# Moving VectorE's low weight parts behind the small stages of half a product

## The chip, the cores and the metric

The kernel runs on one core of a Trainium2 chip. The metric is device time in microseconds (us), the median of repeated runs; smaller is better. The engines are TensorE (PE, matmul; PEld is its weight load), VectorE (DVE), ScalarE (ACT), GpSimd (POOL) and the DMA queues, of which SP's brings in the weights. Each engine works through its own list of instructions in order; between engines the program waits on semaphores.

## The reference

The kernel computes two blocks of two transformer layers each on 256 tokens of 1024 features, in float32. In the first block (here layers 0 and 1) a layer mixes differential attention, a gated MLP over chunks and a convolution, and then runs a feed-forward part whose gate has a convolution of three taps; layer 0 carries 256 latent and 256 context tokens, layer 1 takes the context only as keys and values. In the second block (layers 2 and 3) three kinds of attention heads are gated and summed:

```
def diff_attn(q, k, v, lam):                       # layers 0, 1
    p = softmax(q k^T * B_QK_DIM ** -0.5);  a = p[:, :, 0] - lam * p[:, :, 1]
def hybrid_mixer(h, ...):                          # layers 2, 3
    o_a = dsa_attention(qa, ka, va, qi, ki, wi)    # 6 heads, the 64 best keys of an indexer
    o_b = chunk_band_attention(...)                # 5 heads, with a table of relative positions
    o_c = forgetting_attention(...)                # 5 heads, with a decay and a causal mask
    gates = sigmoid(gate_logits)                   # 3 x 1024 columns of the projection
    y = gates0 * (o_a @ w_branch[:384]) + gates1 * (o_b @ ...) + gates2 * (o_c @ ...)
    return y @ w_out
```

Every layer is modulated by vectors that a product of a condition vector with a large matrix gives (`w_mod`, `ada_w`).

## The kernel before

Activations stand transposed, features on the 128 partitions and tokens along the free axis, and stay in SBUF from start to end. The weights (some 350 MB read in all) stream through a ring of four buffers, `ring`. To keep float32's accuracy, a weight matrix `w` is split into a high part, a rounded copy that ACT makes (`hi`, L1053), and a low part, `w - hi`, that VectorE makes in place in the ring (`lo`, L1389). The activations are split alike. A product of 128 columns is then, for each of its eight k tiles, three matmuls: high by high (L817), high by low (L818), low by high (L819). The products with the branch matrices (L860) and those of the attention take the plain values.

There are 490 such splits. While TensorE works on product s, ACT and VectorE make the parts of product s + 2 (`AHEAD = 2`); three buffers hold high parts (`HIS = 3`), so the high part of s + 2 waits until TensorE is through with product s − 1. The table `SPLITS_AT[gi]` says which splits are issued at product `gi`.

One order of stages, written out by `stage_order()`, serves all engines: every engine walks through the same list and issues its own share of each stage, if it has one. Between the products the small stages are woven in. Every product has two halves of four k tiles; after each half the order takes a "beat", one step from each task under way: what follows from the last product (`after`), a longer task beside the products (`beside`: convolution taps, attention, indexer, heads), and in the first block the rows of modulation (`steady`):

```
def product(self, key, then=()):
    for part in range(2):
        self.order.append(("product", GI[key], part))
        self.beat()
```

Five stages matter below.

- Heads of layers 2 and 3. They run beside the 24 products of the gate logits (`ga`); 32 items (16 heads by two blocks of queries), one in each beat, in the order b, c, a. An item's scores are made by TensorE (L1013); VectorE scales and masks them (L1810, or L1802 and L1806 in c), takes their maximum (L1812, L1814); ACT takes the exponential and its sum (L1328); one beat later VectorE divides (L1820, L1822); one beat after that TensorE transposes (L1020); then it multiplies with the values (L1030). In a beat VectorE first divides for the item before and then scores the next one.
- Attention of layers 0 and 1 has the same form: maxima L1608 and L1610, exponential L1209, mixing of the two softmaxes L1618 to L1623, transposes L955, sums with the values L965, and their copy out by VectorE, L1627.
- Branch products of layers 2 and 3: four pairs of halves in plain float32 (L860); VectorE multiplies each sum with its gate (L1832), adds the three (L1836) and makes the low part (L1838). That drains TensorE's banks. Here the splits that are issued belong to the products that follow, `out`.
- Down products of layer 0: two phases of 16 products. In the beats stand the residual (L1658) and rows of modulation (L1413), four in three products, each a multiplication of a row of 1024 weights that POOL's DMA brings (L1866) into one of two buffers.
- Feed-forward of layer 1: gate and value products in turns, with the rotary tables of layers 2 and 3 (`tables`, L1697 to L1720) ahead of the first ones.

On ACT and on VectorE a split stands in the stage `product`, ahead of the beat that follows the first half:

```
def product(gi, part):
    for t in SPLITS_AT[gi] if part == 0 else ():
        split(t)
```

Of the kernel before, what the change touches and what calls it, by code (L numbers as in the profile page):

```python
# [207 lines left out]
def split_plan():  # L208


    out, done, begun = [], AHEAD, 0
    for grp in GROUPS:
        begun += grp.split >= 0
        now = []
        while done < min(begun + AHEAD, len(SPLITS)) and GROUPS[SPLITS[done]].chunk < grp.chunk + RING:
            now.append(done)
            done += 1
        out.append(now)
    return out


SPLITS_AT = split_plan()
# [1150 lines left out]
def vector_program(nc, prog, m, order):  # L1373
# [10 lines left out]
    def split(t):  # L1384

        grp = GROUPS[SPLITS[t]]
        plain, rounded = m.weights(grp)
        q.wait_ge(*at("hi", t))
        tt(rounded, plain, m.high(grp).bitcast(F32), ALU.subtract).then_inc(*lows.inc("lo", t))  # L1389
# [2 lines left out]
        q.wait_ge(*at("inputs"))  # L1392

    def product(gi, part):
        for t in SPLITS_AT[gi] if part == 0 else ():
            split(t)

    def mods0():
# [425 lines left out]
    def branch_out(layer, c, i):  # L1824
# [9 lines left out]
        for b in (1, 2):  # L1834
# [4 lines left out]
            *made.inc("y_low", layer, j))  # L1839

    stages = dict(start=start, product=product, mod=mod, norm=norm, final=final, lam=lam, conv_in=conv_in, tap=tap,
                  conv_centre=conv_centre, conv_root=conv_root, conv_norm=conv_norm, qk_root=qk_root, qk_norm=qk_norm,
                  qk_out=qk_out, vg_norm=vg_norm,
# [282 lines left out]
```

## Time and profile before

| what | value |
|---|---|
| time, median of 3 runs | 2289.73 us (2285.88 to 2290.07) |
| the profiled execution | 2293.07 us, span 2291.8 us |
| mean granted clock of TensorE | 0.941 |
| PE busy | 2023.2 us (88%) |
| DVE busy | 1524.9 us (67%) |
| ACT busy | 901.2 us (39%) |
| POOL busy | 276.4 us (12%) |
| read from HBM | 351.24 MB, 154 GB/s |

The span is what the trace covers; 1.27 us of the execution's time lie around it. Busy time counts an engine's own instructions, and an engine that is not busy waits for another engine, for a transfer or for nothing that shows. Stages of the span, roughly: layer 0 up to 820 us (attention 172 to 300, down products 545 to 611 and 740 to 817), layer 1 up to 1240 (attention 900 to 980, feed-forward from 1030), layer 2 up to 1760 (heads 1370 to 1480, branch products 1498 to 1543), layer 3 to the end (heads 1890 to 2000, branch products 2016 to 2062).

### The profile page before, as it was taken

The page shows a single profiled execution, that of the slowest core. Times are in us where ns is not written, and L with a number is a line of the kernel's source. Part 1 is how long each engine was busy: PE and PEld are TensorE (multiplying, and loading weights), DVE is VectorE, ACT ScalarE, POOL GpSimd, SP SyncE. Part 2 cuts the span into 40 slices and gives each one's busy share as a digit, 9 for nine tenths or more (in the row PEclk, how much of TensorE's full clock was granted, in tenths as well). Part 3 has the DMA queues.
Part 4 walks back from the last instruction along what each step waited for, and adds up shares of the span by engine and source line. Part 5 has one row for each costly group of instructions (what it writes and reads, how often), then busy time and mean ns, then how long its engine had stood idle before and what let it go on. Part 6 is the DMA issues. An engine that isn't in the chain of part 4 may idle for free.

```text
span 2291.8 us, 30749 instructions
## 1 busy us (share of the span) xinstructions
PE 2023.2 (88%) x12376; PEld 1758.0 (77%) x12376; DVE 1524.9 (67%) x2742; ACT 901.2 (39%) x1513; POOL 276.4 (12%) x343
## 2 busy tenths in 40 slices
PE   4887658799999979768999998999999998899998
PEld 4775537587788668568999886768999886768998
DVE  3697768976687678788866475546456476546445
ACT  2323432332133143434454444524444444524443
POOL 0020000122122102011210110001210110000220
PEclk9999868899999979879999999999999999999999
DMA  8232113346765734155654332234554342234543
GB/s 321 70 133 93 63 52 134 129 176 217 261 234 206 259 141 157 64 205 203 244 182 176 134 138 74 84 127 161 184 186 175 134 147 83 71 122 159 187 167 133
DMA packets 70494, 354.29 MB, mean 155 GB/s; under 512 B 7504, under 2 KB 11984, under 8 KB 48080
## 3 DMA queue, kind: packets, MB, share of 16 engines
q1 hardware_dynamic: 43712, 255.32, 30.8%
q0 software_dynamic: 26640, 97.01, 11.8%
q8 instruction: 98, 1.61, 0.3%
q14 instruction: 44, 0.36, 0.0%
HBM read 351.24 MB, written 1.05 MB: 154 GB/s over the span
## 4 chain that ended last, share of the span: by engine, by line
PE 57%; DVE 28%; ACT 6%; DMA 5%; issue 3%; SPq 1%; POOL 0%; DVEq 0%; ACTq 0%
PE psum L817 15%; PE psum L819 15%; PE psum L818 15%; DVE sb_mod_scratch L1413 6%; DVE r_ring L1389 5%; DMA sb_modring<-w_modT 4%; PE psum L860 3%; ACT sb_hi L1053 3%; PE psum L844 3%; DVE sb_tmp L1509 2%; PE psum L766 1%; DVE sb_tmp L1454 1%; ACT sb_tmp L1328 1%; PE psum L875 1%; DVE sb_cols L1608 1%
## 5 line engine op out<-in xcount | busy, mean ns | idle before, releaser
L817 PE MATMUL psum<-r_h_hi,sb_hi 128*128 128x256 f32 (+1 forms) x2608 | 833.3, 320 | 51.8 <-DVE r_h_lo L1446 24.8
L1389 DVE TENSOR_TENSOR r_ring<-sb_ring,sb_hi 128x1024 fp32r<-128x1024 f32 (+3 forms) x490 | 558.2, 1141 | 436.3 <-ACT sb_hi L1053 435.5
L819 PE MATMUL psum<-r_h_hi,r_ring 128*128 128x256 f32 (+1 forms) x2608 | 808.3, 310 | 0.0
L818 PE MATMUL psum<-r_h_lo,sb_hi 128*128 128x256 f32 (+1 forms) x2480 | 765.3, 309 | 0.0
L1053 ACT ACTIVATE sb_hi<-sb_ring 128x1024 fp32r<-128x1024 f32 (+3 forms) x490 | 477.6, 976 | 612.2 <-PE psum L819 554.6
L817 PEld LDWEIGHTS psum<-r_h_hi,sb_hi 128*128 128x128 f32 x2608 | 502.1, 193 | 124.8 <-issue 61.6
L819 PEld LDWEIGHTS psum<-r_h_hi,r_ring 128*128 128x128 f32 x2608 | 503.4, 193 | 26.0
L818 PEld LDWEIGHTS psum<-r_h_lo,sb_hi 128*128 128x128 f32 x2480 | 480.0, 194 | 21.8
L1413 DVE SCALAR_TENSOR_TENSOR sb_mod_scratch<-sb_modring,sb_crow 128x1024 f32<-128x1024 f32 x224 | 287.3, 1283 | 70.8 <-DMA sb_modring<-w_modT 56.6
L817 PE MATMUL psum<-r_arena,sb_hi 128*128 128x256 f32 (+1 forms) x704 | 221.1, 314 | 10.7 <-DVE r_ring L1389 10.5
L819 PE MATMUL psum<-r_arena,r_ring 128*128 128x256 f32 (+1 forms) x704 | 219.1, 311 | 0.0
L818 PE MATMUL psum<-r_arena,sb_hi 128*128 128x256 f32 (+1 forms) x704 | 219.1, 311 | 0.0
L1901 POOL TENSOR_TENSOR r_arena<-sb_tmp,r_arena 128x256 fp32r<-128x256 f32 (+1 forms) x88 | 122.9, 1396 | 688.3 <-ACT r_arena L1268 688.0
L1866 POOL DMA_DIRECT2D sb_modring<-w_modT x176 | 96.7, 549 | 894.8 <-DVE sb_mod_scratch L1413 769.3
L817 PEld LDWEIGHTS psum<-r_arena,sb_hi 128*128 128x128 f32 x704 | 133.4, 189 | 24.4 <-DVE r_ring L1389 16.9
L819 PEld LDWEIGHTS psum<-r_arena,r_ring 128*128 128x128 f32 x704 | 133.5, 190 | 8.3
L818 PEld LDWEIGHTS psum<-r_arena,sb_hi 128*128 128x128 f32 x704 | 133.6, 190 | 7.7
L860 PE MATMUL psum<-sb_mix,sb_ring 128*128 128x256 f32 (+1 forms) x288 | 84.7, 439 | 5.1 <-DVE sb_tmp L1832 5.1
L860 PEld LDWEIGHTS psum<-sb_mix,sb_ring 128*128 128x128 f32 (+1 forms) x288 | 54.6, 208 | 34.6 <-issue 19.9
L1261 ACT ACTIVATE sb_tmp<-sb_tmp 128x512 f32<-128x512 f32 (+1 forms) x44 | 23.1, 525 | 141.0 <-DVE sb_tmp L1680 141.0
L1509 DVE SCALAR_TENSOR_TENSOR sb_tmp<-sb_arena,sb_params,sb_tmp 128x512 f32<-128x512 f32 (+1 forms) x120 | 76.3, 678 | 0.0
L844 PE MATMUL psum<-sb_hi,r_h_hi 128*128 128x512 f32 (+4 forms) x208 | 57.6, 380 | 20.2 <-ACT sb_arena L1149 9.5
(246 smaller groups left out, 2079.8 us busy)
## 6 DMA issues: line engine op xcount, KB each, us to landing
sb_ring<-w_stream SPq DMA_DIRECT2D x174, 1024.0 KB, 4.8
sb_modring<-w_modT POOLq DMA_DIRECT2D x176, 512.0 KB, 4.1
sb_ring<-w_stream SPq DMA_DIRECT2D x64, 704.0 KB, 4.0
sb_arena<-w_mod SPq DMA_DIRECT2D x8, 512.0 KB, 13.0
sb_ring<-w_stream SPq DMA_DIRECT2D x4, 912.0 KB, 4.5
sb_ring<-w_stream SPq DMA_DIRECT2D x6, 512.0 KB, 3.6
sb_ring<-w_stream SPq DMA_DIRECT2D x4, 768.0 KB, 4.1
sb_ring<-w_stream SPq DMA_DIRECT2D x4, 640.0 KB, 3.8
```

The lines of the kernel that those rows point to most:

```text
L817: mm(m.now[:, 0:n], hi[:, k, :], z_hi, start=begin, stop=False)
L818: mm(m.now[:, 0:n], hi[:, k, :], z_lo, start=False, stop=False)
L819: i = mm(m.now[:, 0:n], lo[:, k, :], z_hi, start=False, stop=end)
L844: i = mm(m.token_banks[tt][:, 0:ncol], z[:, tt * P:(tt + 1) * P], w[:, k, 0:ncol], start=begin, stop=end)
L860: i = mm(bank[:, 0:T], w[r0:r1, k, part * P:(part + 1) * P], m.mix[r0:r1, k, 0:T], start=n == 0, stop=n == 2)
L1053: act(m.high(grp), m.weights(grp)[0], ACT.Copy).then_inc(*highs.inc("hi", t))
L1261: act(t, t, ACT.Silu).then_inc(*made.inc("act", layer, j))
L1389: tt(rounded, plain, m.high(grp).bitcast(F32), ALU.subtract).then_inc(*lows.inc("lo", t))
L1413: i = stt(m.mod_scratch[:], w[:, 0:D], 1.0, m.rows[min(vec, 1)][:], ALU.mult, ALU.mult, accum_out=m.mod(layer, which, k, vec % 2))
L1509: stt(y, a, m.p1("conv_w", 1, i * TAPS + d), y, ALU.mult, ALU.add).then_inc(*made.inc("tap", layer, d, i))
L1866: nc.gpsimd.dma_start(m.modring[n % 2][:], src).then_inc(*landed[n % 2].dma("mod_landed", n))
L1901: tt(lo, t, hi.bitcast(F32), ALU.subtract).then_inc(*made.inc("hid_low", layer, j))
```

## The change

VectorE issues the low parts of a product's table entry at its second half in place of its first. ACT's high parts stay at the first half.

```
@@ vector_program
     def product(gi, part):
-        for t in SPLITS_AT[gi] if part == 0 else ():
+        for t in SPLITS_AT[gi] if part == 1 else ():
             split(t)
```

The lists of TensorE, ACT, POOL and SP are the same before and after; VectorE's holds the same instructions in another order. Three places of it follow.

VectorE in the heads of layer 2, branch c, one gate product. `sb_cols0` to `sb_cols3` are the statistics of four items, `sb_hi` and `r_ring` the high and low parts of weights. Before:

```order
L1814 TENSOR_SCALAR sb_cols3<-sb_cols3 128x1
L1389 TENSOR_TENSOR r_ring2_51<-sb_ring2,sb_hi0 128x8x128
L1820 RECIPROCAL sb_cols3<-sb_cols3 128x1
L1822 TENSOR_SCALAR sb_tmp6<-sb_tmp6,sb_cols3 128x256
L1802 TENSOR_SCALAR sb_tmp5<-psum,sb_arena 128x128
L1806 TENSOR_TENSOR sb_tmp5<-sb_tmp5,sb_modring0 128x128
L1812 TENSOR_REDUCE sb_cols0<-sb_tmp5 128x1
L1814 TENSOR_SCALAR sb_cols0<-sb_cols0 128x1
L1820 RECIPROCAL sb_cols0<-sb_cols0 128x1
L1822 TENSOR_SCALAR sb_tmp5<-sb_tmp5,sb_cols0 128x128
```

and after:

```order
L1814 TENSOR_SCALAR sb_cols3<-sb_cols3 128x1
L1820 RECIPROCAL sb_cols3<-sb_cols3 128x1
L1822 TENSOR_SCALAR sb_tmp6<-sb_tmp6,sb_cols3 128x256
L1802 TENSOR_SCALAR sb_tmp5<-psum,sb_arena 128x128
L1806 TENSOR_TENSOR sb_tmp5<-sb_tmp5,sb_modring0 128x128
L1812 TENSOR_REDUCE sb_cols0<-sb_tmp5 128x1
L1814 TENSOR_SCALAR sb_cols0<-sb_cols0 128x1
L1389 TENSOR_TENSOR r_ring2_51<-sb_ring2,sb_hi0 128x8x128
L1820 RECIPROCAL sb_cols0<-sb_cols0 128x1
L1822 TENSOR_SCALAR sb_tmp5<-sb_tmp5,sb_cols0 128x128
```

The low part stood between the maximum of one item (`sb_cols3`) and its division; now it stands between the maximum and the division of the next (`sb_cols0`).

VectorE in the branch products of layer 2. `sb_tmp0` to `sb_tmp2` are the gated sums of one half, `r_h_lo` the low part of the result. Before:

```order
L1389 TENSOR_TENSOR r_ring2_51<-sb_ring2,sb_hi0 128x1024
L1832 TENSOR_TENSOR sb_tmp0<-psum,sb_arena 128x256 x2
L1832 TENSOR_TENSOR sb_tmp1<-psum,sb_arena 128x256
L1836 TENSOR_TENSOR sb_tmp0<-sb_tmp0 128x256
L1836 TENSOR_TENSOR sb_tmp0<-sb_tmp0,sb_tmp1 128x256
L1838 TENSOR_TENSOR r_h_lo_54<-sb_tmp0,r_h_hi_53 128x256
L1389 TENSOR_TENSOR r_ring3_52<-sb_ring3,sb_hi1 128x8x128
L1389 TENSOR_TENSOR r_ring3_52<-sb_ring3,sb_hi2 128x8x128
L1832 TENSOR_TENSOR sb_tmp1<-psum,sb_arena 128x256
L1832 TENSOR_TENSOR sb_tmp2<-psum,sb_arena 128x256 x2
L1836 TENSOR_TENSOR sb_tmp1<-sb_tmp1,sb_tmp2 128x256 x2
L1838 TENSOR_TENSOR r_h_lo_54<-sb_tmp1,r_h_hi_53 128x256
```

and after:

```order
L1832 TENSOR_TENSOR sb_tmp1<-psum,sb_arena 128x256
L1832 TENSOR_TENSOR sb_tmp2<-psum,sb_arena 128x256 x2
L1836 TENSOR_TENSOR sb_tmp1<-sb_tmp1,sb_tmp2 128x256 x2
L1838 TENSOR_TENSOR r_h_lo_54<-sb_tmp1,r_h_hi_53 128x256
L1389 TENSOR_TENSOR r_ring3_52<-sb_ring3,sb_hi1 128x8x128
L1389 TENSOR_TENSOR r_ring3_52<-sb_ring3,sb_hi2 128x8x128
L1832 TENSOR_TENSOR sb_tmp0<-psum,sb_arena 128x256 x2
L1832 TENSOR_TENSOR sb_tmp1<-psum,sb_arena 128x256
```

The pair of low parts (`sb_hi1`, `sb_hi2`) stood ahead of the second half's gating and now stands behind it.

VectorE in the first down phase of layer 0. `sb_modring0` and `sb_modring1` are the two buffers of rows of modulation. Before:

```order
L1389 TENSOR_TENSOR r_ring0_49<-sb_ring0,sb_hi0 128x768
L1658 SCALAR_TENSOR_TENSOR sb_x<-psum,sb_mods,sb_x 128x256 x2
L1413 SCALAR_TENSOR_TENSOR sb_mod_scratch,sb_mods<-sb_modring0,sb_crow0 128x1024
L1413 SCALAR_TENSOR_TENSOR sb_mod_scratch,sb_mods<-sb_modring1,sb_crow0 128x1024
L1421 TENSOR_TENSOR sb_mods<-sb_mods,sb_const 128x8
L1389 TENSOR_TENSOR r_ring0_49<-sb_ring0,sb_hi1 128x640
```

and after:

```order
L1658 SCALAR_TENSOR_TENSOR sb_x<-psum,sb_mods,sb_x 128x256 x2
L1413 SCALAR_TENSOR_TENSOR sb_mod_scratch,sb_mods<-sb_modring0,sb_crow0 128x1024
L1389 TENSOR_TENSOR r_ring0_49<-sb_ring0,sb_hi0 128x768
L1413 SCALAR_TENSOR_TENSOR sb_mod_scratch,sb_mods<-sb_modring1,sb_crow0 128x1024
L1421 TENSOR_TENSOR sb_mods<-sb_mods,sb_const 128x8
L1389 TENSOR_TENSOR r_ring0_49<-sb_ring0,sb_hi1 128x640
```

The first low part (768 columns) now stands behind the residual and one row of modulation; the second (640 columns) keeps its neighbours.

## Rows read from the trace of the kernel before

**Rows 1.** Waits of the whole run: waiting line, releaser, us in all, times, longest

```profile
DVE r_ring L1389 <- ACT sb_hi L1053: 435.5, 334, 6.5
...
PE psum L1020 <- DVE sb_tmp L1822: 34.4, 30, 2.1
...
PE psum L817 <- DVE r_ring L1389: 18.9, 14, 4.9
...
PE psum L955 <- DVE sb_tmp L1623: 14.4, 10, 3.5
```

**Rows 2.** Timeline of VectorE, heads of layer 2, branch c: start, duration, line, idle before

```profile
1409.18 1.23 DVE L1389 TENSOR_TENSOR r_ring<-sb_ring,sb_hi 128x1024 fp32r<-128x1024 f32 x1 [1.62 <-ACT sb_hi L1053]
...
1412.53 0.16 DVE L1820 RECIPROCAL sb_cols<-sb_cols 128x1 f32<-128x1 f32 x1 [0.56 <-ACT sb_tmp L1328]
...
1416.13 1.23 DVE L1389 TENSOR_TENSOR r_ring<-sb_ring,sb_hi 128x1024 fp32r<-128x1024 f32 x1 [1.62 <-ACT sb_hi L1053]
```

**Rows 3.** Timeline of VectorE, heads of layer 2, branches b and a

```profile
1443.39 1.22 DVE L1389 TENSOR_TENSOR r_ring<-sb_ring,sb_hi 128x1024 fp32r<-128x1024 f32 x1 [1.61 <-ACT sb_hi L1053]
...
1449.81 1.23 DVE L1389 TENSOR_TENSOR r_ring<-sb_ring,sb_hi 128x1024 fp32r<-128x1024 f32 x1 [1.61 <-ACT sb_hi L1053]
```

**Rows 4.** Timeline of TensorE, heads of layer 2

```profile
1371.03 0.33 PE L1020 MATMUL psum<-sb_const,sb_tmp 128*128 128x128 f32 x1 [1.96 <-DVE sb_tmp L1822]
...
1411.02 0.41 PE L1020 MATMUL psum<-sb_const,sb_tmp 128*128 128x128 f32 x2 [1.34 <-DVE sb_tmp L1822]
...
1464.51 0.41 PE L1020 MATMUL psum<-sb_const,sb_tmp 128*128 128x128 f32 x2 [0.85 <-DVE sb_tmp L1822]
```

**Rows 5.** Timeline of ACT, heads of layer 2, branch c

```profile
1408.11 1.04 ACT L1053 ACTIVATE sb_hi<-sb_ring 128x1024 fp32r<-128x1024 f32 x1
```

**Rows 6.** Waits from 1250 to 1500 us, heads of layer 2

```profile
PE psum L1020 <- DVE sb_tmp L1822: 16.0, 14, 2.0
```

**Rows 7.** Waits from 1770 to 2020 us, heads of layer 3

```profile
PE psum L1020 <- DVE sb_tmp L1822: 18.4, 16, 2.1
```

**Rows 8.** Busy time by stretch: us, PE, PEld, DVE, ACT, POOL, PEclk, DMA share, GB/s

```profile
1370.00:1390.00 20.00, 17.45 (x80) 13.95 (x81) 9.72 (x28) 8.84 (x25) 0.00 (x0) 0.66 0.19 73
1890.00:1900.00 10.00, 5.91 (x34) 4.76 (x33) 6.30 (x20) 3.56 (x11) 0.00 (x0) 0.91 0.19 77
1620.00:1670.00 50.00, 50.00 (x423) 50.00 (x422) 24.12 (x27) 23.40 (x34) 12.67 (x9) 1.00 0.52 185
```

**Rows 9.** Timeline of VectorE, branch products of layer 2

```profile
1513.56 2.36 DVE L1389 TENSOR_TENSOR r_ring<-sb_ring,sb_hi 128x1024 fp32r<-128x1024 f32 x2 [6.49 <-ACT sb_hi L1053]
```

**Rows 10.** Timeline of ACT, the same stretch

```profile
1512.47 2.00 ACT L1053 ACTIVATE sb_hi<-sb_ring 128x1024 fp32r<-128x1024 f32 x2 [5.86 <-DMA sb_ring<-w_stream]
```

**Rows 11.** Timeline of TensorE, the same stretch

```profile
1516.31 3.95 PE L860 MATMUL psum<-sb_mix,sb_ring 128*128 128x256 f32 x7 [2.56 <-DVE sb_tmp L1832]
```

**Rows 12.** The page's costliest groups: busy, mean ns, idle before, releaser

```profile
L1413 DVE SCALAR_TENSOR_TENSOR sb_mod_scratch<-sb_modring,sb_crow 128x1024 f32<-128x1024 f32 x224 | 287.3, 1283 | 70.8 <-DMA sb_modring<-w_modT 56.6
...
L860 PE MATMUL psum<-sb_mix,sb_ring 128*128 128x256 f32 (+1 forms) x288 | 84.7, 439 | 5.1 <-DVE sb_tmp L1832 5.1
```

**Rows 13.** Waits from 172 to 300 us, attention of layer 0

```profile
DVE r_ring L1389 <- ACT sb_hi L1053: 15.5, 7, 2.6
DVE sb_mix L1627 <- PE psum L965: 12.6, 4, 5.2
```

**Rows 14.** Waits from 900 to 980 us, attention of layer 1

```profile
DVE r_ring L1389 <- ACT sb_hi L1053: 10.1, 7, 2.6
```

**Rows 15.** Waits from 545 to 611 us, first down phase of layer 0

```profile
DVE sb_mod_scratch L1413 <- DMA sb_modring<-w_modT: 22.1, 12, 3.6
...
PE psum L817 <- DVE r_ring L1389: 5.0, 4, 3.4
```

**Rows 16.** Waits from 740 to 817 us, second down phase of layer 0

```profile
PE psum L817 <- DVE r_ring L1389: 5.4, 3, 2.8
```

**Rows 17.** Timeline of TensorE, feed-forward of layer 1

```profile
1048.57 0.58 PE L817 MATMUL psum<-r_h_hi,sb_hi 128*128 128x256 f32 x1 [4.94 <-DVE r_ring L1389]
```

More of the change, by code:

```diff
@@ L1394, in product @@
     def product(gi, part):
-        for t in SPLITS_AT[gi] if part == 0 else ():
+        for t in SPLITS_AT[gi] if part == 1 else ():
             split(t)
```

## The prediction

> **What bounds the kernel now.** I read the waits of the whole run first [rows 1]. VectorE waits 435.5 us in 334 pieces for the high part (the ACT copy, L1053) that its low part (L1389) subtracts. That is far the longest wait of VectorE, but VectorE is busy in 67% of the span and TensorE in 88%, so most of it costs nothing. What costs is what TensorE then waits for: 34.4 us in 30 pieces before L1020, the transposes of the attention heads of layers 2 and 3, for VectorE's normalising L1822; 14.4 us before L955, the same in layers 0 and 1; only 18.9 us for the low parts themselves (L817 behind L1389). The reader should see two opposite prices there: a low part that is late is cheap today, a low part that makes a head's small step late is dear.
>
> The timeline of VectorE in the heads says why [rows 2]. The low part starts at 1409.18 after a wait of 1.62 and the next at 1416.13, again after 1.62: one gate product (two halves, a head item in each) takes 6.95 us in branch c. Between them stands one more wait, 0.56 for the exponential (L1328). In branches b and a the product takes 6.42 (1443.39 to 1449.81) with the same 1.61 [rows 3]. TensorE stops once in each product, 1.34 in c, 0.85 in a [rows 4], so its own work is 6.95 − 1.34 = 5.6 and 6.42 − 0.85 = 5.6. VectorE's order is the longer loop, and the loop contains: exponential, then the high part (1.04 at 1408.11 [rows 5], without a gap behind the exponential on ACT's queue), then the low part, and only then the normalising that the exponential had already made possible.
>
> **The change part by part.** Only VectorE's order moves; the 490 low parts and all else are the same instructions.
>
> Heads of layers 2 and 3. Behind the change the 1.62 goes: after the second item's maximum VectorE comes to L1820 and waits 0.56 for its exponential, as the other item does now; while it normalises and scores the next item, ACT makes the high part, and the low part (1.23 at 1409.18) stands where the other 0.56 was and covers it. So one wait of 0.56 stays and 1.62 is saved: 6.95 − 1.62 = 5.33 in c and 6.42 − 1.61 = 4.81 in a and b. Both are under TensorE's 5.6, so TensorE becomes the bound, and its waits before L1020 go. They are 16.0 in layer 2 [rows 6] and 18.4 in layer 3 [rows 7], 34.4 in all: this is the ceiling, 0 the floor. I leave the first of each layer standing (1.96 at 1371.03 [rows 4], the same taken for layer 3; there the pipeline of heads fills, and the steady loop has not begun): 34.4 − 2 × 1.96 = 30.5. What is late next is TensorE itself; the low part is still issued one and a half products (8.4 us) before its use.
>
> TensorE's clock there. The granted clock is 0.66 of full over 1370:1390, 0.91 in 1890:1900, and 1.00 in 1620:1670 where TensorE is busy 50.00 of 50 [rows 8]; the two levels are 1.2 and 2.4 GHz, so 0.66 means that most of that stretch ran at the lower one. It begins with the first waits of the heads. If the waits go, 20 × 0.34 + 10 × 0.09 = 7.7 could come back; if the first ones stay, nothing. I take −3. The Trainium skill ("TensorE: Matmul & The Clock Gate", section "HAM oscillation — how this bites in real kernels") says that idle gaps between groups of matmuls put the array back to its lower clock and that the groups behind them pay for it. The trace agrees in direction (0.66 behind a gap of 1.96), but layer 3's heads, with as many waits [rows 7], begin at 0.91, so it does not say how much returns; by the Trainium skill's rule alone the term would be the whole 7.7.
>
> Branch products (once in layers 2 and 3). VectorE starts a pair of low parts at 1513.56 after 6.49, for a high part that waits 5.86 for the ring's DMA [rows 9, 10], and the gating of finished branch sums (L1832) stands behind the pair. TensorE, whose banks that gating drains, stops 2.56 at 1516.31 [rows 11]. The line has 5.1 of such waits in all [rows 12]. The change puts gating ahead of the pair; the sums it needs were done long before, so VectorE does it in the time in which it now waits. −5, floor 0; what comes next, the output products, needs that pair only after all branches.
>
> Attention of layers 0 and 1. VectorE waits 15.5 (7) for high parts in 172:300 [rows 13] and 10.1 (7) in 900:980 [rows 14]. On TensorE only the 14.4 of L955 [rows 1] can come back. Against it: the low part now sometimes fills the wait for the attention sums (L1627, 12.6 in 4 [rows 13]); where it stands behind that wait instead, it costs its 1.23. With four in layer 0 and as a guess one in layer 1 that is 5 × 1.23 = 6.2, so 14.4 − 6.2 = 8.2 at best, 6.2 lost at worst. I take −6, nearer the gain, because most of VectorE's waits for high parts (15.5 in 7, 2.2 each, in layer 0) are larger than 1.23.
>
> Down products of layer 0. Here the move can hurt. Between the halves stand rows of modulation (L1413), each waiting for its own DMA: 22.1 in 12 in 545:611, 1.84 each, and with 1.28 of its own work [rows 12] 3.1 [rows 15]. TensorE already waits 5.0 (4) there for low parts, and 5.4 (3) in 740:817 [rows 16]. Two of three low parts now stand one row later. At worst each of the seven waits grows by a row, 7 × 3.1 = 21.7. But a wait, once taken, gives the later low parts their lead back, and the rows come at DMA's pace whichever side of a low part they are; where a row is taken ahead of a low part, POOL's load of the row after next (L1866) even goes out earlier. So a phase pays less than one row. I take +2.3 for the first, three quarters of a row, and 0 for the second, whose end is set by VectorE's last residual: the same instructions stand ahead of it.
>
> Feed-forward of layer 1. The wait of 4.94 at 1048.57 for a low part [rows 17] is one behind the rotary tables, which VectorE works through in one piece; the first low part now goes behind that piece, but the one that ends the wait does so already. Later ones stand behind one more step: +0.5, between 0 and one low part and a modulation row's work, 1.23 + 1.28 = 2.5.
>
> Elsewhere (feed-forward of layers 2 and 3) TensorE is busy 50.00 of 50 [rows 8] and covers half a product of lateness: 0.
>
> Sum: −30.5 − 3 − 5 − 6 + 2.3 + 0.5 = −41.7. Against the profiled execution, 2293.07 (span 2291.8 and 1.27 around it), 2251.4. That execution is 0.15% above the median 2289.73, from which the same sum gives 2248.0. I predict 2249. A difference under 0.2%, 4.6 us, can't be told from no change here.
>
> **Rivals.** *The heads keep a VectorE loop.* The low part now delays the other item's normalising by 1.23, where its exponential took 0.56, so TensorE could wait at the other half's transpose. For: rows 2 show that VectorE has only 0.27 to spare in c. Against: it has 0.8 in a and b, and the loop's sum is shorter. Half of the head term and the clock's 3 stay: 2249 + 15.3 + 3 = 2267. Chance 0.18.
>
> *The clock comes back whole*: 4.7 more, and the first waits of 3.9 shrink too: 2249 − 4.7 − 3.9 = 2240. The Trainium skill's rule above speaks for it. For: 0.66 stands where the waits are, 1.00 where there are none. Against: 0.91 with the same waits in layer 3. Chance 0.18.
>
> *Slower: low parts behind modulation rows.* If layer 0's two down phases (32 products, two thirds of the low parts = 21) lose a full row at each, 21 × 3.1 = 65: 2249 − 2 + 65 = 2312. It decides once TensorE's 18.9 behind L1389 grows by more than the 44 that the rest gains. For: those rows already wait for DMA. Against: TensorE's waits there are 10.4 in both phases, so most low parts have lead today. Chance 0.06.
>
> *Nothing to measure*: the waits before L1020 only change their releaser, to TensorE's own scores or ACT's copies. For: ACT stands in the same loop. Against: ACT is busy in 39% of the span, and its order is untouched. 2286. Chance 0.05.
>
> **Numbers.** The forecast has 0.53, the rest as given. Range 2230 to 2275: below, the ceilings of heads (3.9), clock (4.7), attention (2.2) and down (2.3), some 14 under 2249, and a few us for the spread of runs; above, the loop rival and the down phases' worse bound. Faster 0.89, same 0.05, slower 0.06.
>
> **What would show it.** In the heads low parts 5.6 apart instead of 6.95 and 6.42; L1020 behind L1822 near 4 instead of 34.4; the wait for high parts far under 435.5; no stop before L860; L955's waits roughly halved. TensorE's waits for L1389 may rise from 18.9 to 25. Wrong it is if low parts in the heads stay over 6 apart with L1020 waiting, or if the waits for L1389 in 545:611 and 740:817 pass 40.

## The result, and the profile after

The changed kernel takes 2216.58 us (median of 5 runs, 2213.01 to 2219.29) against 2289.73 before (5 runs beside them, 2282.48 to 2294.6): a ratio of 0.9685, 95% interval 0.9665 to 0.9705. That is 73 us less, where 41 were forecast (2249), and below the range of 2230 to 2275. The profiled execution took 2215.76 us, with a span of 2214.4 and a granted clock of 0.944.

TensorE's list is the same in both kernels, so the start of the same instruction in both timelines shows where the time went. Times in us from the span's start:

| stretch, from one TensorE instruction to another | before | after | change | forecast |
|---|---|---|---|---|
| start to the first feed-forward products of layer 0 | 430.8 | 428.1 | −2.7 | −3 |
| layer 0's feed-forward with its down products | 386.7 | 386.3 | −0.4 | +2.3 |
| layer 1's mixer | 213.7 | 208.2 | −5.5 | −3 |
| layer 1's gate and value products (1031.26 to 1153.01) | 121.8 | 116.1 | −5.6 | +0.5 |
| heads of layer 2, first L1020 to first L860 | 127.3 | 104.1 | −23.2 | −16.5 |
| branch products of layer 2, first L860 to first L817 behind them | 44.7 | 37.2 | −7.5 | −2.5 |
| heads of layer 3 | 124.5 | 104.1 | −20.4 | −16.9 |
| branch products of layer 3 | 44.9 | 37.2 | −7.7 | −2.5 |
| all else | 797.4 | 792.9 | −4.5 | 0 |

(The forecast's attention term is put half to each layer, its clock term 2.5 to layer 2 and 0.5 to layer 3; for the heads stand the waits of [rows 6] and [rows 7], each less 1.96.) The changes add up to 77.4, the difference of the two spans. That is 4 more than the medians give, because the execution traced before, 2293.07, was slower than its median.

The waits of the whole run after, columns as in [rows 1]:

```profile
DVE r_ring L1389 <- ACT sb_hi L1053: 246.2, 235, 3.9
...
PE psum L817 <- DVE r_ring L1389: 25.2, 18, 5.5
...
PE psum L955 <- DVE sb_tmp L1623: 9.2, 5, 4.3
...
PE psum L1020 <- DVE sb_tmp L1822: 0.8, 2, 0.4
```

L1020 went from 34.4 to 0.8; the first wait of each layer, which the forecast left standing, is gone too. L817 behind L1389 rose from 18.9 to 25.2, where 25 was forecast.

VectorE's timeline after, heads of layer 2 in branch c, columns as in [rows 2]:

```profile
1393.52 0.17 DVE L1820 RECIPROCAL sb_cols<-sb_cols 128x1 f32<-128x1 f32 x1 [0.67 <-ACT sb_tmp L1328]
...
1395.15 1.22 DVE L1389 TENSOR_TENSOR r_ring<-sb_ring,sb_hi 128x1024 fp32r<-128x1024 f32 x1
1396.28 0.16 DVE L1820 RECIPROCAL sb_cols<-sb_cols 128x1 f32<-128x1 f32 x1
...
1398.92 0.16 DVE L1820 RECIPROCAL sb_cols<-sb_cols 128x1 f32<-128x1 f32 x1 [0.67 <-ACT sb_tmp L1328]
```

The low part waits for nothing, the division behind it finds its exponential done, and one wait of 0.67 is left where [rows 2] had 1.62 and 0.56. A product now takes 1398.92 − 1393.52 = 5.40. In branch a:

```profile
1421.06 0.29 DVE L1810 SCALAR_TENSOR_TENSOR sb_tmp<-psum,sb_arena 128x128 f32<-128x128 f32 x1 [0.65 <-PE psum L1013]
...
1421.77 1.22 DVE L1389 TENSOR_TENSOR r_ring<-sb_ring,sb_hi 128x1024 fp32r<-128x1024 f32 x1
...
1427.19 1.22 DVE L1389 TENSOR_TENSOR r_ring<-sb_ring,sb_hi 128x1024 fp32r<-128x1024 f32 x1
```

Low parts stand 5.42 apart, and VectorE waits 0.65 for TensorE's scores: TensorE has become the bound, as forecast. Two stretches after, the heads and the branch products of layer 2, columns as in [rows 8]:

```profile
1360.00:1445.00 85.00, 85.00 (x594) 71.05 (x594) 61.19 (x172) 51.56 (x138) 0.00 (x0) 1.00 0.26 94
1459.00:1497.00 38.00, 38.00 (x152) 25.32 (x151) 19.74 (x47) 12.40 (x15) 0.00 (x0) 1.00 0.35 131
```

TensorE is never idle there and has its full clock. The same branch products before, in the stretch behind the stop of [rows 11], a row that the prediction had not read:

```profile
1516.00:1526.00 10.00, 9.69 (x20) 6.11 (x21) 7.26 (x19) 1.25 (x3) 0.00 (x0) 0.50 0.20 66
```

The stop of 2.56 was followed by 10 us at 0.50, the lower of the two levels. At half the clock 10 us hold the work of 5: that is the other part of the 7.5 us. After, VectorE's gating (L1832) runs ahead of the pair of low parts, which has its high parts when VectorE comes to it:

```profile
1467.92 1.08 DVE L1832 TENSOR_TENSOR sb_tmp<-psum,sb_arena 128x256 f32<-128x256 f32 x3
...
1475.96 2.35 DVE L1389 TENSOR_TENSOR r_ring<-sb_ring,sb_hi 128x1024 fp32r<-128x1024 f32 x2
```

and in the page's groups the line lost its waits and 10 us of busy time against [rows 12]:

```profile
L860 PE MATMUL psum<-sb_mix,sb_ring 128*128 128x256 f32 (+1 forms) x288 | 74.6, 401 | 0.0
```

### The profile page after: what moved, and what is told of

The parts are those of the page before. It is cut to its first block, busy times and chain, and to the rows that moved or that the text cites. A ratio compares the mean times of both kernels' runs of the same rounds, so it can differ in the third digit from the quotient of the medians.

```text
span 2214.4 us, 30749 instructions
## 1 busy us (share of the span) xinstructions
PE 1997.7 (90%) x12376; PEld 1746.8 (79%) x12376; DVE 1517.4 (69%) x2742; ACT 903.8 (41%) x1513; POOL 276.1 (12%) x343
## 4 chain that ended last, share of the span: by engine, by line
PE 66%; DVE 21%; DMA 6%; ACT 3%; issue 2%; SPq 1%; POOL 0%; DVEq 0%; ACTq 0%
PE psum L817 17%; PE psum L818 16%; PE psum L819 16%; DVE sb_mod_scratch L1413 6%; DMA sb_modring<-w_modT 5%; PE psum L860 3%; PE psum L844 3%; DVE r_ring L1389 3%; PE psum L766 1%; DVE sb_tmp L1454 1%; PE psum L1013 1%; DVE sb_tmp L1509 1%; PE psum L875 1%; PE psum L1030 1%; DVE r_h_lo L1446 1%
## 5 line engine op out<-in xcount | busy, mean ns | idle before, releaser
L817 PE MATMUL psum<-r_h_hi,sb_hi 128*128 128x256 f32 (+1 forms) x2608 | 834.1, 320 | 49.0 <-DVE r_h_lo L1446 22.1
L1389 DVE TENSOR_TENSOR r_ring<-sb_ring,sb_hi 128x1024 fp32r<-128x1024 f32 (+3 forms) x490 | 551.1, 1127 | 246.3 <-ACT sb_hi L1053 246.2
L817 PEld LDWEIGHTS psum<-r_h_hi,sb_hi 128*128 128x128 f32 x2608 | 502.3, 193 | 121.4 <-issue 52.2
L819 PEld LDWEIGHTS psum<-r_h_hi,r_ring 128*128 128x128 f32 x2608 | 502.9, 193 | 26.4
L1413 DVE SCALAR_TENSOR_TENSOR sb_mod_scratch<-sb_modring,sb_crow 128x1024 f32<-128x1024 f32 x224 | 290.7, 1298 | 81.5 <-DMA sb_modring<-w_modT 70.7
L817 PE MATMUL psum<-r_arena,sb_hi 128*128 128x256 f32 (+1 forms) x704 | 220.0, 313 | 14.3 <-DVE r_ring L1389 14.3
L1901 POOL TENSOR_TENSOR r_arena<-sb_tmp,r_arena 128x256 fp32r<-128x256 f32 (+1 forms) x88 | 119.9, 1362 | 611.3 <-ACT r_arena L1268 611.0
L817 PEld LDWEIGHTS psum<-r_arena,sb_hi 128*128 128x128 f32 x704 | 133.1, 189 | 26.9 <-DVE r_ring L1389 19.3
L1689 DVE TENSOR_TENSOR sb_tmp<-sb_tmp,psum 128x256 f32<-128x256 f32 (+1 forms) x88 | 42.9, 487 | 51.3 <-PE psum L819 36.9
L860 PE MATMUL psum<-sb_mix,sb_ring 128*128 128x256 f32 (+1 forms) x288 | 74.6, 401 | 0.0
L1089 ACT ACTIVATE r_h_hi<-sb_tmp,sb_mods 128x256 fp32r<-128x256 f32 x88 | 43.0, 506 | 68.0 <-DVE sb_tmp L1454 68.0
```

Of the source, the lines that this page charges most:

```text
L817: mm(m.now[:, 0:n], hi[:, k, :], z_hi, start=begin, stop=False)
L819: i = mm(m.now[:, 0:n], lo[:, k, :], z_hi, start=False, stop=end)
L860: i = mm(bank[:, 0:T], w[r0:r1, k, part * P:(part + 1) * P], m.mix[r0:r1, k, 0:T], start=n == 0, stop=n == 2)
L1089: act(m.h_hi_r[:, k, v * T:(v + 1) * T], m.half[10 + j % 4], ACT.Identity, bias=m.mod(layer, shift, k, v)).then_inc(*made.inc("h_high", la ...
L1413: i = stt(m.mod_scratch[:], w[:, 0:D], 1.0, m.rows[min(vec, 1)][:], ALU.mult, ALU.mult, accum_out=m.mod(layer, which, k, vec % 2))
L1901: tt(lo, t, hi.bitcast(F32), ALU.subtract).then_inc(*made.inc("hid_low", layer, j))
```

## The experiments

All compute the same outputs in full, and all but one, the changed kernel again, differ from one of the two kernels by a line or two. "Late" means a product's second half. The times beside each are those of the kernel before on the same chip.

**Heads alone.** VectorE's low parts late only at the gate-logit products of layers 2 and 3:

```
-        for t in SPLITS_AT[gi] if part == 0 else ():
+        for t in SPLITS_AT[gi] if part == int(GROUPS[gi].key[0] == "ga") else ():
```

> The low parts stand in the second half only at the gate-logit products of layers 2 and 3, everywhere else in the first half as before. Theory A (VectorE's loop in the heads was the bound, its removal also ends the low clock behind TensorE's stops): the heads alone give what the trace of the changed kernel shows there, 24.8 + 22.0 = 46.7 us, so about 2243 us; low parts 4.8 to 5.4 us apart, granted clock 1.00 in the stretch of the heads. Theory B (the prediction's sizes: 30.5 of idle and 3 of clock): about 2256 us. Rival (the gain in the heads comes from the products ahead of them, which also changed): 2270 us or more.

Measured 2250.46 us against 2290.3, ratio 0.9825 (0.9804 to 0.9847): 40 us, between theories A and B and far from the rival. The heads take 106.8 and 104.1 us from the first L1020 to the first L860. Theory A's granted clock of 1.00 holds in layer 3 and behind the start of layer 2; there the first wait, 1.51, is left, and the clock is 0.66 over 1374 to 1384 us. TensorE's waits:

```profile
PE psum L860 <- DVE sb_tmp L1832: 4.9, 2, 2.5
PE psum L1020 <- DVE sb_tmp L1822: 3.0, 2, 1.5
```

The heads are the larger half of the gain and need nothing from the other stages; their own size, without a slow start that one execution has and another has not, is 20.4 us a layer. Theory A's 24.8 for layer 2 held such a start: from transpose to transpose the first two products took 17.1 us in the trace of the kernel before. In the three kernels below that leave the heads as before they took 13.9, and the heads of layer 2 124.4 or 124.5, not 127.3 (two of the three have the slow start in layer 3, and 127.3 there).

**Branch products alone.** Late only at the branch products of layers 2 and 3:

```
-        for t in SPLITS_AT[gi] if part == 0 else ():
+        for t in SPLITS_AT[gi] if part == int(GROUPS[gi].key[0] == "branch") else ():
```

> The low parts stand in the second half only at the branch products of layers 2 and 3 (one pair in each layer). Theory A (the stop of 2.56 us and the lower clock of about 10 us behind it both go, 7.5 in each layer): 15 us faster, about 2275 us, with the granted clock at 1.00 through the branch products. Theory B (the stop alone, 2.5 in each layer): 5 us faster, about 2285 us, the clock still at 0.50 for a while.

Measured 2276.73 against 2290.3, ratio 0.9942 (0.9924 to 0.9961): 13.6 us, theory A. The branch products take 37.2 us in both layers, and the stretch over them in layer 2 shows the clock:

```profile
1496.00:1540.00 44.00, 44.00 (x203) 31.32 (x202) 24.25 (x54) 15.70 (x19) 0.00 (x0) 1.00 0.36 132
```

So moving four low parts behind two gatings, two in each layer, gave 14 us. L1020 still waits 36.7 there: the two gains are separate.

**Layers 0 and 1 alone.** Late only where the product belongs to them:

```
-        for t in SPLITS_AT[gi] if part == 0 else ():
+        for t in SPLITS_AT[gi] if part == int(GROUPS[gi].key[1] < DEPTH) else ():
```

> The low parts stand in the second half only in layers 0 and 1. Theory A (by the two traces, stage by stage: attention of both layers 7.5, down products 1.5, feed-forward of layer 1 6.3 faster): about 15 us faster, 2275 us. Theory B (the prediction's terms: 6 faster in attention, 2.3 and 0.5 slower in the down products and the feed-forward): 3 us faster, 2287 us.

Measured 2276.71 against 2290.3, ratio 0.9935 (0.9915 to 0.9955): 13.6 us, theory A. Its gate and value products of layer 1 take 117.5, its mixer of layer 1 208.0; the 1.5 of the down products doesn't show, layer 0's feed-forward took 386.7 as before. The three parts sum to 40 + 13.6 + 13.6 = 67 of the 73; the rest lies within their intervals.

**High parts late too.** The changed kernel, with ACT's high parts moved as well:

```
 def product(gi, part):          # scalar_program
-        for t in SPLITS_AT[gi] if part == 0 else ():
+        for t in SPLITS_AT[gi] if part == 1 else ():
```

> As the changed kernel, but ACT's high parts stand in the second half too, so that a low part again stands right behind its high part. Theory A (what counts in the heads is that VectorE comes to the low part when its high part is long done): the loop of exponential, high part, low part, division is back, low parts 6.4 to 6.95 us apart and TensorE's waits before L1020 near 34 us; the gain of the heads (47 us) is lost, about 2263 us. Rival (what counts is only that the low part comes half a product later, so that its work falls beside other work): as the changed kernel, 2217 us.

Measured 2269.73 against 2290.3, ratio 0.9903 (0.9882 to 0.9924). Theory A: the gain of the heads is gone, though VectorE's list is the changed kernel's, row for row. TensorE's wait, and VectorE's timeline in the heads of layer 2, branch c:

```profile
PE psum L1020 <- DVE sb_tmp L1822: 32.7, 31, 1.9
```

```profile
1406.53 1.23 DVE L1389 TENSOR_TENSOR r_ring<-sb_ring,sb_hi 128x1024 fp32r<-128x1024 f32 x1 [1.51 <-ACT sb_hi L1053]
...
1410.31 0.16 DVE L1820 RECIPROCAL sb_cols<-sb_cols 128x1 f32<-128x1 f32 x1 [0.67 <-ACT sb_tmp L1328]
...
1413.47 1.23 DVE L1389 TENSOR_TENSOR r_ring<-sb_ring,sb_hi 128x1024 fp32r<-128x1024 f32 x1 [1.51 <-ACT sb_hi L1053]
```

Low parts are 6.94 apart again, each behind a wait of 1.51 for its high part. It isn't the half product of lateness that pays, but that a low part no longer follows straight on its high part, which itself stands straight behind an exponential in ACT's queue. The branch products keep their 7.5 us in each layer here (37.2 each). The 53 us over the changed kernel are more than the heads' 2 × 18.5: layer 1's mixer took 217.5 and its gate and value products 121.9, which theory A had not counted.

**A stop put into the branch products.** The changed kernel, with one wait on TensorE, two in all:

```
 def branch(gi, part):           # tensor_program
+        if part == 1 and SPLITS_AT[gi]:
+            q.wait_ge(*at("hi", SPLITS_AT[gi][-1]))
```

> As the changed kernel, with one wait more on TensorE in each of layers 2 and 3: before the second half of the second branch product it waits for the second high part of the pair, which by the trace of the changed kernel ends 2.1 us after TensorE comes there. VectorE's order is that of the changed kernel. Theory A (a stop of some 2 us there puts TensorE on its lower clock for about 10 us, whatever causes the stop): 2 x (2.1 + 4.9) = 14 us more than the changed kernel, with granted clock near 0.50 for some 7 to 10 us behind the stop. Theory B (the lower clock in the kernel before came from something else in the old order): 2 x 2.1 = 4 us more, clock 1.00.

Measured 2222.97 against 2291.85, ratio 0.9707 (0.9684 to 0.973), and the changed kernel in the same job 2217.59, ratio 0.9674 (0.9651 to 0.9698): some 5 us more, with intervals that overlap, so that the trace decides. There the branch products take 41.1 and 41.0 us, 3.9 and 3.7 over the changed kernel's, between the theories. TensorE's timeline and two stretches (lines behind the added two have numbers higher by two):

```profile
1473.66 2.93 PE L862 MATMUL psum<-sb_mix,sb_ring 128*128 128x256 f32 x6 [2.24 <-ACT sb_hi L1055]
```

```profile
1473.00:1477.00 4.00, 3.33 (x8) 2.72 (x9) 3.05 (x5) 0.92 (x2) 0.00 (x0) 0.57 0.00 0
1477.00:1487.00 10.00, 10.00 (x41) 6.47 (x39) 6.70 (x18) 1.25 (x3) 0.00 (x0) 1.00 0.29 105
```

The stop alone does lower the clock, but for some 3.5 us here (in layer 3 too, behind a stop of 2.27), where the old order's 2.56 was followed by 10.

**A longer stop.** The same with the second low part in place of the high part:

```
-            q.wait_ge(*at("hi", SPLITS_AT[gi][-1]))
+            q.wait_ge(*at("lo", SPLITS_AT[gi][-1]))
```

> As stall_in_branch, but TensorE waits at the same place for the second low part of the pair, which in the changed kernel ends 5.1 us after TensorE comes there (stall_in_branch: a shown stop of 2.24 and 3.4 us at the lower clock; the kernel before: 2.56 and 10.2 us). Theory A (a longer stop is followed by at least as long a stretch at the lower clock as the kernel before had): 10 us or more near 0.50 in each of layers 2 and 3, so 2 x (5.1 + 5) = 20 us more than the changed kernel, about 2238 us. Theory B (the length of that stretch does not hang on the stop, and 10.2 us came from what VectorE and ACT did in the old order): 3.4 us near 0.50, 2 x (5.1 + 1.7) = 14 us more, about 2231 us.

Measured 2230.32 against 2289.91, ratio 0.9723 (0.9687 to 0.9759), some 13 us more than the changed kernel on another chip, in runs from 2222.92 to 2233.93. The two layers answer differently to the same stop. TensorE in layer 2, and stretches of layer 2 (first) and layer 3:

```profile
1478.26 4.21 PE L862 MATMUL psum<-sb_mix,sb_ring 128*128 128x256 f32 x9 [5.23 <-DVE r_ring L1391]
```

```profile
1478.00:1491.00 13.00, 12.74 (x27) 8.53 (x28) 5.45 (x14) 0.83 (x2) 0.00 (x0) 0.50 0.19 72
1979.00:1982.50 3.50, 3.50 (x9) 2.81 (x10) 2.57 (x7) 0.42 (x1) 0.00 (x0) 0.51 0.00 0
1982.50:1992.00 9.50, 9.50 (x38) 6.33 (x37) 4.24 (x11) 0.83 (x2) 0.00 (x0) 1.00 0.34 112
```

13 us at 0.50 in layer 2, 3.5 in layer 3, where the stop was 5.16; the branch products take 48.6 and 44.2 us. So neither theory holds. That a stop lowers the clock is shown (here twice, in the experiment before twice, and in none of the ten stretches of the five kernels that have no stop there: 37.2 us each); how long the lower clock lasts does not follow from the stop. In the old order it was 10 us each time, behind stops of 2.40 to 2.63: the four kernels of this study that keep it took 44.7 to 45.0 us in each of their eight stretches of branch products. Why that was so regular stays open.

**Feed-forward of layer 1 alone.**

```
-        for t in SPLITS_AT[gi] if part == 0 else ():
+        for t in SPLITS_AT[gi] if part == int(GROUPS[gi].key[0] in ("gate", "value") and GROUPS[gi].key[1] == 1) else ():
```

> The low parts stand in the second half only at the gate and value products of layer 1; everywhere else as before. Theory A (VectorE is the bound there, and the move takes away its waits for high parts, 3.8, and shortens its rows of modulation, 29.3 to 25.9 us for 20 of them): 5 to 6 us faster, about 2284 us, with the gain between 1030 and 1160 us of the trace. Theory B (the prediction's term): 0.5 slower, 2290 us. The gain shown in the trace decides, since 5 us is near what the times can tell.

Measured 2287.96 against 2291.85, ratio 0.9981 (0.9962 to 1.0): too small for the times. In the trace the gate and value products take 116.4 us against 121.8 before, theory A. Layer 0's feed-forward, which the edit does not touch, was 4.8 longer in this trace, all else differs by less than 3; but the gate and value products scatter little: 121.7 to 121.8 in three kernels with the old order there, 115.1 to 118.0 in seven with the new one. VectorE in this stretch (1030 to 1160 us) before, from the waits and from the groups by line:

```profile
DVE r_ring L1389 <- ACT sb_hi L1053: 6.2, 13, 0.5
```

```profile
L1413 DVE SCALAR_TENSOR_TENSOR sb_mod_scratch<-sb_modring,sb_crow 128x1024 f32<-128x1024 f32 x20 | 29.3, 1467 | 3.1 <-DMA sb_modring<-w_modT 1.8 <-DVE sb_tmp L1689 0.5
```

and in this experiment (1033 to 1158 us):

```profile
DVE r_ring L1389 <- ACT sb_hi L1053: 0.9, 1, 0.9
```

```profile
L1413 DVE SCALAR_TENSOR_TENSOR sb_mod_scratch<-sb_modring,sb_crow 128x1024 f32<-128x1024 f32 x20 | 26.6, 1329 | 3.5 <-DMA sb_modring<-w_modT 3.0
```

VectorE lost 5.3 of waits for high parts and 2.7 of work on the same 20 rows, 1.2 of which went to longer waits for the rows' DMA, and the stretch got 5.4 shorter: VectorE's list is the bound here. The waits weigh most: with all high parts late the rows are as short (26.4 us for the 20), the waits for high parts are back at 8.2, and the stretch takes 121.9. Why the same rows took 1467 ns and now 1329 was not tried by an edit, but the traces point to a subtraction on GpSimd (L1901, the low part of a hidden activation): over all eleven, 188 of the 202 rows that began while one ran took over 1.5 us, 2 of the 66 that one joined later did, and none of the other 2372 (at most 1.23). Of the 20 rows here 9 were long before and 4 in this experiment.

**The changed kernel again, and a version with two places picked.**

> The changed kernel itself, for comparison on the same chip: a ratio of 0.967 to 0.970 to the kernel before, about 2217 us. Its heads are bound by TensorE at 5.4 us a product, its branch products run at clock 1.00.

Measured 2217.59 against 2291.85, ratio 0.9674 (0.9651 to 0.9698), as before. The picked version keeps VectorE's low parts early in layer 0's first down phase, and makes ACT's high parts late in layer 0's mixer:

```
 def product(gi, part):          # scalar_program
-        for t in SPLITS_AT[gi] if part == 0 else ():
+        for t in SPLITS_AT[gi] if part == int(GROUPS[gi].key[1] == 0 and GROUPS[gi].key[0] not in ("gate", "value", "down")) else ():
 def product(gi, part):          # vector_program
-        for t in SPLITS_AT[gi] if part == 1 else ():
+        for t in SPLITS_AT[gi] if part == int(GROUPS[gi].key[0:3] != ("down", 0, 0)) else ():
```

> As the changed kernel, but with two places picked by the traces so far: VectorE's low parts in the first half again in the first down phase of layer 0 (2.4 us slower there in the changed kernel), and ACT's high parts in the second half in the mixer of layer 0 (with them, the attention of layer 0 was 7.3 us faster than before in place of 3.2). If both hold when put together: 2.4 + 4 = 6 us faster than the changed kernel, about 2210 us. Rival (these differences hang on where the products before end, not on the order): within 2 us of the changed kernel.

Measured 2210.58, ratio 0.9654 (0.9628 to 0.968): 7 us under the changed kernel, with intervals that overlap. That is what the expectation had, by luck in part. In the traces the stretch up to layer 0's feed-forward takes 423.7 us (426.5 to 430.2 in five kernels with the changed order there, 425.0 with all high parts late), so one trace speaks for the mixer's part. The part of the down phases does not show: layer 0's feed-forward took 389.3 here and 386.3 and 391.0 in two executions of the changed kernel. Over all kernels of this study it lies between 383.5 and 391.5, in no order that follows the edit. A gain of 2 us can't be read from such a stretch in one trace; choosing that place was a mistake.

## Why the prediction was wrong

It had the mechanism in the heads and the sign, and its sum was too small by 32 us (by 36 against the two traces). Three steps failed: TensorE's own time in the heads, the price of the stop in the branch products, and the bound of layer 1's feed-forward. They make 10.3, 10.1 and 6.1 of the 36. Step by step:

- **Heads of layers 2 and 3: −30.5 forecast, −40.8 measured** (2 × 20.4), a term mis-sized in two ways. TensorE's own time for a product was taken as its period less the idle that the timeline shows, 5.6. It is 5.41. The rows of before show why, TensorE ahead of the wait of 1.34 in [rows 4], and the same place after:

```profile
1409.40 0.28 PE L819 MATMUL psum<-r_h_hi,r_ring 128*128 128x256 f32 x1
```

```profile
1395.34 0.28 PE L819 MATMUL psum<-r_h_hi,r_ring 128*128 128x256 f32 x1
1395.46 0.38 PE L1020 MATMUL psum<-sb_const,sb_tmp 128*128 128x128 f32 x2
```

  In a full stream the next instruction starts 0.12 after this matmul's start though its row shows 0.28; before a stop the whole 0.28 is shown as work, so each stop hides 0.16. With 5.41 the saving is 5 × (6.95 − 5.41) + 11 × (6.42 − 5.41) = 18.8 a layer, and with the first wait of 1.96, which was left standing and went, 20.8. The loop rival, that VectorE would keep the bound, was wrong: the 5.33 and 4.81 worked out for VectorE lie under 5.41, the first only just.
- **TensorE's clock in the heads: −3 forecast.** The clock was worth 2.8 in layer 2 of the profiled execution and nothing to speak of in layer 3. The kernels with the old order in the heads show it: the three stretches whose heads start with some 14 us at 0.50 took 127.3, the five with some 3.5 us there 124.4 to 124.6. So −3 came out, but by luck: it was picked between 0 and 7.7, and the slow start is not in every execution. The rival that the clock comes back whole had its signs, 1.00 throughout and the first waits gone, and the wrong price: where VectorE was the bound, a slow TensorE cost 2.8 and not the 6.8 that 0.66 looked like.
- **Branch products: −5 forecast, −15.1 measured.** This step failed in kind. The stop was counted, and the clock was weighed in the heads, yet not here, where TensorE is the bound behind the stop and pays for a lower clock in full: 5 us in each layer. The traces show 0.50 behind the stop, 1.00 without it, and the stops put in by hand lowered it again. The Trainium skill ("TensorE: Matmul & The Clock Gate", section "HAM oscillation — how this bites in real kernels"), which the prediction used for the heads alone, tells of matmuls that start at the lower clock behind a wait for DMA. The trace agrees that matmuls behind a stop pay for it, 10 us at 0.50. But the waits told of there are longer than the 2.56 here and the 1.96 of the heads, so by that section alone neither had to lower the clock; here the measurement decides.
- **Feed-forward of layer 1: +0.5 forecast, −5.6 measured.** This step failed in its sign: the prediction looked at TensorE's one long wait and took the rest to be covered. VectorE's list sets the pace there, so its waits for high parts, 6.2 in that stretch, counted.
- **Attention of layers 0 and 1: −6 forecast, −8.2 measured** (−2.7 and −5.5, each with the rest of the mixer in it), at its bound of 8.2. The first is near the scatter: that stretch takes 430.8 to 435.5 in the four kernels with the old order there and 426.5 to 430.2 in five with the new one. Layer 1's mixer takes 212.2 to 213.9 and 207.0 to 209.0. L955's waits went from 14.4 to 9.2. The reason given against, that the wait for the attention sums loses its filling, is there: L1627 in 170 to 297 us after, against 12.6 in [rows 13]:

```profile
DVE sb_mix L1627 <- PE psum L965: 19.9, 4, 9.1
```

- **Down products of layer 0: +2.3 forecast, −0.4 measured**, where two executions of the changed kernel differ by 4.7, so neither the forecast nor its sign can be told. TensorE's waits for low parts there, 542 to 610 and 739 to 814 us after, against 5.0 and 5.4 in [rows 15, 16]:

```profile
PE psum L817 <- DVE r_ring L1389: 5.7, 5, 1.6
...
PE psum L817 <- DVE r_ring L1389: 6.3, 4, 3.4
```

  The slower rival, a full row of modulation at each of 21 low parts, did not happen.
- **The rest, −4.5**, is spread over stretches in which neither order should matter; layer 3 behind its branch products took 230.2 before, 226.8 after, and 227.5 to 230.5 in the other kernels. Its cause stays open.

The range failed because each term was capped by the idle time that the views show. The idle hidden in matmul rows, the clock behind a stop and a stage where VectorE is the bound all lie on the far side of such a cap. Two sums are off besides, and change nothing here: the ceilings under the forecast add up to 13.1, not some 14, and the rival in which nothing is gained in the heads has 2286 where the terms that it leaves give 2249 + 30.5 + 3 = 2282.5.

## What to carry to other kernels

A step that needs what another engine has only just begun should stand one small task later in its queue than that engine's start, and whatever was ready before should stand ahead of it; moving the producer along with it gives the gain away again. Before a stop of TensorE is priced, read the granted clock of the stretch behind it and ask who is the bound there: behind the stops of 2.56 us here it cost twice what the stop did. And take an engine's own time for a loop from a stretch in which it is never stopped, not from its period less the shown idle.

## What was not expected of the hardware

That the length of a stop does not set how long the lower clock lasts: 2.24 us of stop were followed by some 3.5, 5.2 by 13 in one layer and 3.5 in the other, and about 2.5 by 10, eight times of eight. And that a row of VectorE (L1413) which begins while that subtraction runs on GpSimd took over 1.5 us in place of 1.23 in 188 of 202 cases, while only 2 of the 66 did that GpSimd joined later; this is read from the traces, no edit tested it.
